# Stick-breaking attention: odd pairs of heads score into a second pair of PSUM banks, and the results lie in another order of banks

### What is the reference?

```python
def stick_breaking_attention(qkv):
    q, k, v = jnp.split(qkv.astype(F32), 3, axis=-1)      # 16 heads of 64
    for blk in range(s // SB_BLOCK):                      # 2 blocks of 128 queries
        z = jnp.einsum('bhqd,bhkd->bhqk', q[:, :, q0:end], k[:, :, :end]) * scale
        causal = s_pos[None, :] < t_pos[:, None]
        log_keep = jnp.where(causal, jax.nn.log_sigmoid(-z), 0.0)
        log_after = lax.cumsum(log_keep, axis=3, reverse=True) - log_keep
        wts = jnp.where(causal, jnp.exp(jax.nn.log_sigmoid(z) + log_after), 0.0)
        outs.append(jnp.einsum('bhqk,bhkd->bhqd', wts, v[:, :, :end]))
    ...
# second_block, layer 1:
mix = stick_breaking_attention(x @ sb_w_qkv[j]) @ sb_w_out[j]
# then layer norm, a gated embedding, and a mixture of 16 experts
```

### What does the change do?

Pairs 1, 3 and 5 score into `y_pair[1]`; pairs 0, 2, 4, 6 and 7 stay in `h_pair[0]`. From pair 2 on a pair's scores wait for the second sigmoid of the pair two before it (pair 7 for that of pair 6). Pair 1's scores now wait for the copies of the last v tile (`tile_taken`), which the first product with v waited for. The results of pairs 0 to 3 lie in `y_pair[0]`, those of pairs 4 to 7 in `y_pair[1]`, and the product of pair 4 waits for the second sigmoid of pair 5. Two parts of the output product change places.

```diff
--- before.py
+++ after.py
@@ -193,6 +193,10 @@
         y_bank = [[y_pair[c][:, t, :] for c in range(2)] for t in range(TT)]
         h_bank = [h_pair[0][:, t, :] for t in range(TT)]
         score = [h_pair[0], y_pair[1]]
+
+        def stick_score(p):
+            return score[p % 2 if p < 7 else 0]
+
         turn_pair = ctx.enter_context(nc.psum_tensor("turn", [P, TT, 512], F32))
         turn_bank = [turn_pair[:, t, :] for t in range(TT)]
 
@@ -1023,21 +1027,23 @@
                 second_tile(part)
 
             def stick_breaking():
-                banks = [y_bank[t][c] for t in range(TT) for c in range(2)]
+                banks = [y_bank[t][c] for c in range(2) for t in range(TT)]
 
                 def scores(p):
+                    dst = stick_score(p)
                     if p == 0:
                         pe.wait_ge(masks_ready, TT + 3)
-                    if p >= 1:
-                        pe.wait_ge(taken_ready, p)
                     if p == 1:
                         pe.wait_ge(col_ready, seen(col_ready, 2))
+                        pe.wait_ge(tile_taken, seen(tile_taken, 2 * TT))
+                    if p >= 2:
+                        pe.wait_ge(taken_ready, p if p == 7 else p - 1)
                     for c in range(2):
-                        pe.matmul(h_bank[c][:, 0:ROW], ident_r[:, :], stick_far[:, :], start=True, stop=False)
+                        pe.matmul(dst[:, c, 0:ROW], ident_r[:, :], stick_far[:, :], start=True, stop=False)
                     for at, t, k in ((0, 0, 0), (2 * P + 1, 1, 1), (P + 1, 1, 0)):
                         for c in range(2):
                             rows = slice(HD * c, HD * c + HD)
-                            mm = pe.matmul(h_bank[c][:, at:at + P], qt2[rows, p, t * P:(t + 1) * P],
+                            mm = pe.matmul(dst[:, c, at:at + P], qt2[rows, p, t * P:(t + 1) * P],
                                            kt2[rows, p, k * P:(k + 1) * P], start=False, stop=k < t)
                     mm.then_inc(scores_ready, 1)
 
@@ -1049,8 +1055,8 @@
                     mm.then_inc(prob_turned, 1)
 
                 def pv(p):
-                    if p == 0:
-                        pe.wait_ge(tile_taken, seen(tile_taken, 2 * TT))
+                    if p == 4:
+                        pe.wait_ge(taken_ready, 6)
                     pe.wait_ge(pt_ready, seen(pt_ready))
                     for k in range(2):
                         for c in range(2):
@@ -1082,9 +1088,9 @@
                     if p < 9:
                         turn(p - 1)
                     if p == 8:
-                        part(0, 1)
+                        part(1, 0)
                 pe.wait_ge(xt_lo_ready, seen(xt_lo_ready))
-                part(1, 0)
+                part(0, 1)
                 pe.wait_ge(xt_lo_ready, seen(xt_lo_ready))
                 part(0, 2)
                 part(0, 3)
@@ -1703,10 +1709,10 @@
                     act.wait_ge(scores_ready, seen(scores_ready))
                     if p >= 2:
                         act.wait_ge(w_ready, p - 1)
-                    act.activation(left[:, b], score[0][:, :, 0:ROW], ACT.Sigmoid, scale=-SCALE).then_inc(left_ready, 1)
+                    act.activation(left[:, b], stick_score(p)[:, :, 0:ROW], ACT.Sigmoid, scale=-SCALE).then_inc(left_ready, 1)
                     if p >= 2:
                         act.wait_ge(prob_turned, base + p - 1)
-                    act.activation(taken[:, b], score[0][:, :, 0:ROW], ACT.Sigmoid, scale=SCALE).then_inc(taken_ready, 1)
+                    act.activation(taken[:, b], stick_score(p)[:, :, 0:ROW], ACT.Sigmoid, scale=SCALE).then_inc(taken_ready, 1)
 
                 def copies(p):
                     act.wait_ge(prob_turned, seen(prob_turned))
@@ -1715,7 +1721,7 @@
                 def high_bank(b):
                     act.wait_ge(pv_done, base + 2 * b + 2)
                     act.activation(xt_hi[:, 2 * b:2 * b + 2, :],
-                                   y_bank[b // 2][b % 2][:, :].rearrange("p (k t) -> p k t", k=2), ACT.Copy)\
+                                   y_bank[b % 2][b // 2][:, :].rearrange("p (k t) -> p k t", k=2), ACT.Copy)\
                         .then_inc(xt_hi_ready, 1)
 
                 for j in range(6):
@@ -2305,7 +2311,7 @@
                 def low_bank(b):
                     dve.wait_ge(xt_hi_ready, seen(xt_hi_ready))
                     dve.tensor_tensor(xt_lo[:, 2 * b:2 * b + 2, :],
-                                      y_bank[b // 2][b % 2][:, :].rearrange("p (k t) -> p k t", k=2),
+                                      y_bank[b % 2][b // 2][:, :].rearrange("p (k t) -> p k t", k=2),
                                       xt_hi[:, 2 * b:2 * b + 2, :].bitcast(F32), ALU.subtract).then_inc(xt_lo_ready, 1)
 
                 for at in (0, 2 * P + 1):
```

### What does the profiler show before the change?

How to read it: one execution, slowest core, us unless ns; L and a number is a source line. 1 busy time by engine, 2 the same in 40 slices (tenths; PEclk the granted TensorE clock), 3 DMA queues, 4 the chain that set the end, 5 groups by cost and what they waited for, 6 DMA issues and landing times.

```text
span 1714.7 us, 20867 instructions
## 1 busy us (share of the span) xinstructions
PE 1678.2 (98%) x8520; PEld 1200.2 (70%) x8520; DVE 939.8 (55%) x1314; ACT 641.9 (37%) x836; POOL 63.5 (4%) x91
## 2 busy tenths in 40 slices
PE   8999999999999999999999999999999999999997
PEld 7888887878888888878887788843433777744332
DVE  4755687675565555877676498721122677611122
ACT  4634445363424443553554464411102354311110
POOL 1000001000000000002000000000000000000000
PEclk9999999999999999999999999999999999999999
DMA  7555550655546554623754454799999744899995
GB/s 307 185 186 193 184 184 26 221 175 193 189 170 213 188 195 142 242 84 131 269 187 170 155 184 170 289 411 428 428 428 416 265 158 147 326 428 427 427 427 245
DMA packets 47364, 419.70 MB, mean 245 GB/s; under 512 B 5344, under 2 KB 5344, under 8 KB 9136
## 3 DMA queue, kind: packets, MB, share of 16 engines
q1 hardware_dynamic: 43776, 405.82, 62.4%
q0 software_dynamic: 3504, 12.68, 2.2%
HBM read 417.43 MB, written 1.05 MB: 244 GB/s over the span
## 4 chain that ended last, share of the span: by engine, by line
PE 85%; DMA 7%; DVE 5%; ACT 3%; issue 0%; SPq 0%; DVEq 0%; ACTq 0%
PE y L678 11%; PE y L680 10%; PE y L679 10%; PE hh L1344 10%; PE hh L678 9%; PE hh L680 9%; PE hh L679 9%; DMA wide<-pairs 6%; PE hh L1376 3%; PE turn L1376 3%; PE turn L1223 2%; DVE w_lo L1992 1%; PE y L1387 1%; DMA raw<-units 1%; PE turn L800 1%; PE y L964 1%
## 5 line engine op out<-in xcount | busy, mean ns | idle before, releaser
L1992 DVE TENSOR_TENSOR w_lo<-raw,w_hi 128x2048 fp32r<-128x2048 f32 x192 | 435.9, 2289 | 143.1 <-ACT w_hi L1530 142.4
L1530 ACT ACTIVATE w_hi<-raw 128x2048 fp32r<-128x2048 f32 x193 | 365.3, 1912 | 68.4 <-DMA raw<-units 68.1
L678 PE MATMUL hh<-w_hi,xt_hi 128*128 128x512 f32 x704 | 279.0, 396 | 2.0 <-DVE xt_lo L2103 1.1
L680 PE MATMUL hh<-w_hi,xt_lo 128*128 128x512 f32 x704 | 274.6, 390 | 0.0
L679 PE MATMUL hh<-w_lo,xt_hi 128*128 128x512 f32 x704 | 274.2, 390 | 0.0
L678 PE MATMUL y<-w_hi,xt_hi 128*128 128x512 f32 (+1 forms) x464 | 181.5, 391 | 2.0 <-DVE xt_lo L2103 1.7
L680 PE MATMUL y<-w_hi,xt_lo 128*128 128x512 f32 (+1 forms) x464 | 177.6, 383 | 0.0
L679 PE MATMUL y<-w_lo,xt_hi 128*128 128x512 f32 (+1 forms) x464 | 177.4, 382 | 0.0
L1344 PE MATMUL hh<-wide,work 128*64 128x512 f32 x688 | 154.0, 595 | 8.5 <-DMA wide<-pairs 8.4
L678 PEld LDWEIGHTS hh<-w_hi,xt_hi 128*128 128x128 f32 x704 | 132.2, 188 | 30.6 <-DVE xt_lo L2103 2.9
L680 PEld LDWEIGHTS hh<-w_hi,xt_lo 128*128 128x128 f32 x704 | 132.1, 188 | 28.2
(11 more groups left out here) (392 smaller groups left out, 1862.6 us busy)
## 6 DMA issues: line engine op xcount, KB each, us to landing
raw<-units SPq DMA_DIRECT2D x193, 1024.0 KB
wide<-pairs SPq DMA_DIRECT2D x61, 2048.0 KB
extra<-pairs SPq DMA_DIRECT2D x12, 2048.0 KB
xt_wide<-pairs SPq DMA_DIRECT2D x12, 2048.0 KB
wide<-pairs SPq DMA_DIRECT2D x8, 1024.0 KB
late<-pairs SPq DMA_DIRECT2D x5, 1024.0 KB
raw<-pairs SPq DMA_DIRECT2D x5, 1024.0 KB
spare<-pairs SPq DMA_DIRECT2D x2, 2048.0 KB
```

Of the source, the lines that this page charges most:

```text
L678: pe.matmul(dst, left[0], right[0], start=start, stop=False)
L680: return pe.matmul(dst, left[1], right[0], start=False, stop=stop)
L1530: act.activation(hi[r][:, :], raw[r][:, :], ACT.Copy).then_inc(hi_ready, 1)
L1992: dve.tensor_tensor(lo[r][:, :], raw[r][:, :], hi[r][:, :].bitcast(F32), ALU.subtract)\
```

### How fast was the old version?

| | us |
|---|---|
| median of 3 runs (lowest, highest) | 1715.71 (1715.48, 1716.43) |
| the profiled execution | 1716.75 |
| its span in the profile | 1714.7 |
| TensorE matmul busy (share of the span) | 1678.2 (98%) |
| VectorE busy | 939.8 (55%) |
| ScalarE busy | 641.9 (37%) |

### Did it help?

About level: a run takes 0.16% more time than it did.

The changed kernel takes 1718.51 us (median of 20 runs, 1717.86 to 1720.4), the kernel before 1715.95 us (20 runs, 1715.46 to 1717.59). The ratio is 1.0016, 95% interval 1.0011 to 1.0022: 2.56 us slower, a small loss but a clear one. The span of the profiled execution grew from 1714.7 to 1717.0 us.

A forecast was written before the change was run, and what follows sets the result against it. The prediction took TensorE and VectorE as almost full in attention, and the end as hanging on expert loads. Pair 1's 2.6 us less the loop's 0.8 gave +1.8 us, so 1717.5 us, range 1716.0 to 1718.7.

The forecast's parts named there:

- Pair 1's wait: At pair 1's scores, now behind both copies of the last v tile: its scan starts 2.6 us later, VectorE idle meanwhile.
- The loop's gain from the second banks: In the attention loop, odd pairs' second banks remove TensorE's wait: about 0.7 us gained, at most 1.1 with small gaps.
- The sum, 2.6 less 0.8: At the last turns of the attention loop: pair 1's later scan less the loop's gain, net +1.8 us.
- The time, 1717.5 us: Whole kernel: predicted 1717.5 us, range 1716.0 to 1718.7, with chance 0.92 of staying within 0.2%.
- The order of banks and output parts: In the attention results and output product: the new order only swaps equal work, with no cost counted.
- The shift reaches the end: After attention: the rest follows shifted, as expert loads take buffers TensorE releases and the end hangs on them; net +1.8 us.

### Why the forecast came near, and which step of it failed

The kernel got slower by 2.56 us (1715.95 to 1718.51 us) because pair 1's scores were given the banks that still held the last v tile, and so had to wait until VectorE had copied that tile out. Moving this one wait in the old kernel, with nothing else of the change, made it slower by 4.01 us (1716.16 to 1720.17). Putting pair 1 alone back into the first banks, with the rest of the change kept, took the loss away (1714.95 against 1716.16 us). So that wait is the main cause, and the new banks for pairs 3 and 5 are not.

- **Pair 1's wait, forecast to put its scan 2.6 us later: right.** With TensorE kept busy by unused matmuls up to the end of the copies, and only the wait moved in the old kernel, pair 1's scan starts 3.71 us after the start of the copies instead of 1.19, so 2.52 us later. The kernel takes 2.77 us more (1715.91 to 1718.68).
- **The loop's gain from the second banks, forecast at 0.7 to 1.1 us and put at 0.8 in the sum: right in sign, its size open.** The scores' wait for the second sigmoid disappeared from the waits. With pair 1 in the first banks and the rest of the change kept, the stretch from pair 1's scan to pair 7's became 0.40 us shorter than in the kernel before (18.47 to 18.07), about half of what was forecast. The times show more: that kernel is 1.21 us faster than the kernel before, though the interval of 0.9985 to 1.0003 leaves open whether it is faster at all; and where the wait is moved and filled on both sides, the rest of the change is worth 1.10 us (1718.68 to 1717.58), part of which (0.36 us by the rows) is a loss of the old loop behind the moved wait.
- **The sum, 2.6 less 0.8: a term was missing.** The step that failed is the one that took TensorE's work behind the wait at the durations it had before. Behind 2.70 us of idling its granted clock fell to 0.50, 1.2 GHz instead of 2.4, for 3.3 us in the profiled execution; six transposes took 1.54 us instead of 0.88, and pair 2's scan came 3.23 us after pair 1's instead of 2.86. With 12 unused matmuls in the wait the clock stayed at 1.00 and the changed kernel took 1717.58 us, 1.67 us over the kernel before: the half clock was worth about 0.89 us (2.56 less 1.67). The forecast of +1.8 us fits that kernel, the one without the half clock.
- **The time, 1717.5 us:** one microsecond low. The range to 1718.7 us held the median of 1718.51, and that was in part luck: the half clock was in no term of it, and seven of the 20 runs lie above it, up to 1720.4. Where the mean granted clock over the whole execution was 0.997 the changed kernel took 1719.53 to 1720.4 us, where it was 0.999 or 1.0 it took 1717.86 and 1717.96 us. The spread is largely the clock's: with the wait filled the runs lie between 1717.42 and 1718.37 us.
- **The order of banks and output parts, forecast as free: right.** Alone it took 1716.06 us against 1716.16.
- **The shift reaches the end: right.** Pair 7's scan is 2.92 us late, the last long stretch of transfers 2.53 us, the median 2.56.

On the clock, the Trainium skill's page "TensorE: Matmul & The Clock Gate", Part 1, says that the throttled clock is the default and activity releases it, with levels of 1.2 and 2.4 GHz. The windows here show these two levels, 0.50 and 1.00, and the clock came back to 1.00 while TensorE was at work without a pause. The Trainium skill's same page, under Terms, puts the penalty at about the throttled time times the part of the clock that is missing; by that, 3.3 us at half clock would cost an estimated 1.65 us. The measured 0.89 us is less, and goes ahead of it. The rows show where the rest can have gone: with the wait filled TensorE stood idle for 0.29 and 0.52 us right behind this stretch, waiting for ScalarE and VectorE, and at half clock these two gaps are absent. An estimate from these figures is 1.65 less 0.81, that is 0.84 us.

### What carries over to other kernels?

A second buffer is only as early as its last reader: before giving work another bank, look up what lies in it at the moment of the first use, and let the first user keep the old bank if the new one is still being emptied. Here one pair in eight made the difference between 1718.51 us and 1714.95 us, a loss and none. When a change makes TensorE idle, price the work behind the idle stretch at half clock as well as at full, and where the wait can't be moved, work of the right length in it keeps the clock; too much costs more than it saves (the changed kernel took 1719.71 us with 22 unused matmuls in the wait, 1717.58 with 12, 1718.51 with none).

### What did the runs show that was not expected?

An idle stretch of 2.70 us, in the midst of a kernel whose granted clock is 0.999 on average, was enough to bring TensorE to half clock, and the moment of the fall differs: in the profiled execution of the change it came about 1 us after TensorE had started to work again (1409.2 against 1408.19), for 3.3 us; in that of the old kernel with only the wait moved just before (1408.2 against 1408.38), for 6.7 us. By the medians the half clock thus cost 0.89 us in the one kernel and 1.24 us in the other (4.01 less 2.77, each against the kernel before as measured beside it). The second of these kernels also spread over 2.8 us (1718.79 to 1721.63), and with its wait filled over 0.6 (1718.57 to 1719.14), so most of that spread is the clock's. Whether the clock fell in every run is not shown: the two fastest of the changed kernel's 20 runs have a mean clock of 0.999 and 1.0, no lower than the kernel before. And one matmul call on plain f32 operands is two matmuls in the trace: 11 calls of the filler are 22 rows, about 0.21 us apart, and the six q times k calls of a pair are 12, while the mask's two calls, whose operands the kernel declares as float32r, are two. A filler is sized by the trace's count, not by the calls.
